# The last norm's inverse root: from a GpSimd power to a ScalarE square root and a VectorE reciprocal

**Profiler page.** One profiled execution on the slowest core, in us unless ns is written; L12 is line 12 of the kernel. 1 busy time (PEld: TensorE's weight loads), 2 busy tenths in 40 slices (PEclk: granted clock), 3 DMA queues, 4 the chain that ended last, 5 costly groups with the idle time before them and its releaser, 6 DMA issues.

```text
span 500.1 us, 5171 instructions; the slowest of 8 cores (486.8 to 500.1 us)
## 1 busy us (share of the span) xinstructions
PE 389.0 (78%) x1871; PEld 250.7 (50%) x1871; DVE 319.4 (64%) x554; ACT 213.1 (43%) x296; POOL 123.3 (25%) x163
## 2 busy tenths in 40 slices
PE   5799998999879989989999989899961333454670
PEld 4678765766537757656566875675641000011020
DVE  2857438797786878877886865614475994243332
ACT  3477247766655655566887465211312100000001
POOL 5024721011301000000000010002148778782000
PEclk9799997999999689999999989999986567759567
DMA  8999999999999999999999949969739999999800
GB/s 204 322 333 303 343 344 339 337 312 331 331 339 343 341 303 345 348 336 343 337 332 334 349 165 290 333 250 281 261 119 294 330 336 321 306 337 310 299 36 10
DMA packets 28569, 147.87 MB, mean 296 GB/s; under 512 B 3432, under 2 KB 3464, under 8 KB 17664
## 3 DMA queue, kind: packets, MB, share of 16 engines
q1 hardware_dynamic: 13968, 95.73, 57.3%
q0 software_dynamic: 14192, 51.12, 31.3%
q10 hardware_dynamic: 384, 0.70, 0.5%
HBM read 147.40 MB, written 0.13 MB: 295 GB/s over the span
## 4 chain that ended last, share of the span: by engine, by line
PE 33%; DMA 23%; issue 15%; POOL 11%; DVE 9%; ACT 6%; SPq 1%; DVEq 0%; POOLq 0%; ACTq 0%
PE bank L575 18%; DMA sb_raw<-stream 16%; POOL sb_tile L1814 10%; DMA sb_tile<-peer_v,sb_expert 5%; DVE sb_lo L1260 4%; PE bank L792 3%; ACT sb_hi L949 3%; PE bank L750 2%; DMA sb_ada<-ada_wT 2%; PE bank L546 2%; PE bank L681 1%; DVE sb_ada_junk L1229 1%; PE bank L812 1%; PE bank L602 1%; PE bank L695 1%
## 5 line engine op out<-in xcount | busy, mean ns | idle before, releaser
L1260 DVE TENSOR_TENSOR sb_lo<-sb_raw,sb_hi 128x2048 fp32r<-128x2048 f32 (+2 forms) x65 | 144.6, 2241 | 27.5 <-ACT sb_hi L949 27.2
L949 ACT ACTIVATE sb_hi<-sb_raw 128x2048 fp32r<-128x2048 f32 (+2 forms) x65 | 120.7, 1877 | 33.6 <-DMA sb_raw<-stream 33.6
L923 PE MATMUL bank<-sb_tile,sb_spread 128*32 128x512 f32 x128 | 43.4, 863 | 62.0 <-DMA sb_tile<-peer_v,sb_expert 61.9
L1664 DVE CUSTOM_DVE_ANT_0 sb_dot_junk<-sb_tile,sb_h_rep 128x1024 bf16<-128x1024 f32 x32 | 38.9, 1226 | 47.3 <-DMA sb_tile<-peer_u,sb_expert 47.1
L923 PEld LDWEIGHTS bank<-sb_tile,sb_spread 128*32 128x32 f32 x128 | 5.9, 129 | 96.6 <-issue 55.6
L1769 POOL DMA_DIRECT2D sb_ada<-ada_wT x32 | 17.4, 544 | 137.1 <-DVE sb_mod L1229 137.1
L1229 DVE CUSTOM_DVE_ANT_0 sb_ada_junk<-sb_ada,sb_c_rows 128x1024 bf16<-128x1024 f32 x32 | 38.6, 1227 | 8.6 <-DMA sb_ada<-ada_wT 7.9
L1717 POOL TENSOR_TENSOR sb_stat<-sb_stat 128x1 f32<-128x1 f32 (+3 forms) x13 | 12.6, 975 | 126.7 <-DVE sb_stat L1275 126.7
L575 PE MATMUL bank<-sb_hi,sb_xnT_hi 128*96 128x512 f32 (+3 forms) x96 | 38.7, 406 | 2.2 <-DVE sb_xnT_lo L1324 1.3
L1814 POOL DMA_INDIRECT sb_tile<-peer_u,sb_expert x32 | 34.9, 1090 | 20.8 <-DVE sb_expert L1645 12.5
L575 PE MATMUL bank<-sb_hi,sb_xnT_lo 128*96 128x512 f32 (+3 forms) x96 | 37.3, 391 | 0.0
(11 more groups left out here) (360 smaller groups left out, 687.9 us busy)
## 6 DMA issues: line engine op xcount, KB each, us to landing
sb_raw<-stream SPq DMA_DIRECT2D x84, 1024.0 KB, 19.4
sb_ada<-ada_wT POOLq DMA_DIRECT2D x32, 512.0 KB, 10.2
sb_raw<-stream SPq DMA_DIRECT2D x4, 576.0 KB, 17.2
sb_raw<-stream SPq DMA_DIRECT2D x2, 768.0 KB, 18.8
sb_ctx<-ctx SPq DMA_DIRECT2D x1, 1024.0 KB, 25.4
sb_keys_T<-keys_T SPq DMA_DIRECT2D x1, 1024.0 KB, 16.4
sb_xB<-x ACTq DMA_DIRECT2D x1, 512.0 KB, 6.1
sb_xA<-x SPq DMA_DIRECT2D x1, 512.0 KB, 5.9
```

The costliest lines, as they stand in the source:

```text
L923: ins = e.matmul(acc[h][g * OWN:(g + 1) * OWN, :], spread[:, k, :], tile[:, h * 512:(h + 1) * 512], start=k < HB, stop=k >= N_PICKS - HB)
L949: e.activation(hi_flat(i), raw_flat(i), ACT.Copy).then_inc(hi_done, 1)
L1260: e.tensor_tensor(lo_flat(i), raw_flat(i), hi_flat(i).bitcast(F32), ALU.subtract).then_inc(lo_done, 1)
L1664: e.tensor_tensor_reduce(dot_junk[k % 2], tile, h2_rep, 1.0, 0.0, ALU.mult, ALU.add, dots[:, k:k + 1]).then_inc(*u_dotted.inc(k))
```

**Timings so far.**

| | us |
| --- | --- |
| median of 3 runs | 497.37 (496.3 to 504.85) |
| the profiled execution's own time | 501.89 |
| its span on the slowest core (core 7) | 500.1 |
| spans of the other cores | 486.8 to 494.9 |
| busy, slowest core: PE, DVE, ACT, POOL | 389.0, 319.4, 213.1, 123.3 |

**Reference program.**

```python
def peer(...):                    # 128 experts for each token
    ...
    u_e = u[experts]
    v_e = v[experts]
    a = jax.nn.gelu(jnp.einsum('td,thkd->thk', xb, u_e).astype(jnp.float32), approximate=False)
    return jnp.einsum('thk,thkd->td', (g * a).astype(xb.dtype), v_e)

def rmsnorm_2(x, g):
    xf = x.astype(jnp.float32)
    y = xf * lax.rsqrt(jnp.mean(xf * xf, axis=-1, keepdims=True) + EPS)
    return (y * g.astype(jnp.float32)).astype(x.dtype)

    # the end of the second block
    x = x + g2 * peer(h2, ...)
    return rmsnorm_2(x, final_g)
```

**Modification.** The last norm no longer uses the GpSimd helper. VectorE makes mean + eps, ScalarE takes its square root into a column of its own, VectorE takes the reciprocal and scales. GpSimd's program ends with the issue of the last gather. After the last Gelu, ScalarE also takes one square root of an old statistic, whose result nobody reads: it stands ahead of the two squares.

```diff
--- before.py
+++ after.py
@@ -301,7 +301,8 @@
                                           ("mid", 0), ("mid", 1), ("mix", 0), ("peer", 0), ("peer", 1), ("end", 0), ("end", 1)])
         mean_done = Events(sem("mean_done"))
         rms_done = Events(sem("rms_done"), [("x", 0), ("x", 1), ("kv", 0), ("kv", 1), ("ql", 0), ("od", 0), ("ffn", 0),
-                                            ("ctx", 0), ("ctx", 1), ("mid", 0), ("mix", 0), ("peer", 0), ("end", 0)])
+                                            ("ctx", 0), ("ctx", 1), ("mid", 0), ("mix", 0), ("peer", 0)])
+        end_mean, end_rooted = Events(sem("end_mean"), [()]), Events(sem("end_rooted"), [()])
         act_scaled = Events(sem("act_scaled"), [("x", 0), ("x", 1), ("ffn",), ("ctx",), ("mix",), ("peer",)])
         dve_scaled = Events(sem("dve_scaled"), [("x", 0), ("x", 1), ("ffn",), ("ctx",), ("mix",), ("peer",)])
         hi_out = Events(sem("hi_out"))
@@ -382,6 +383,7 @@
         for s, n in rms_done.number:
             rms[s, n] = tuple(stat_col(DIFF_H if s == "od" else 1) for _ in range(3))
         mid_half, peer_half, end_half = stat_col(2), stat_col(2), stat_col(2)
+        end_total, end_root, x_root = stat_col(), stat_col(), stat_col()
         posf, lam_s, lam_e, lam_neg = stat_col(NT), stat_col(2), stat_col(2), stat_col()
         att_nmax, att_tot, att_invs = ([stat_col(2) for _ in range(4)] for _ in range(3))
         minus_lam_inv = stat_col(DIFF_H)
@@ -1203,9 +1205,12 @@
                 c = slice(RUNS[r].start, RUNS[r].stop)
                 act.wait_ge(*u_dotted.at(RUNS[r][-1]))
                 e.activation(act_w[:, c], dots[:, c], ACT.Gelu).then_inc(*u_gelu.inc(r))
+            e.activation(x_root, rms["x", 0][1], ACT.Sqrt)
             for h in range(2):
                 c = slice(h * 512, (h + 1) * 512)
                 square("end", h, xs_ffn[OWN_T, c], xA[OWN_T, c], [x_added.at("end", h)], end_half[OWN_T, h:h + 1])
+            act.wait_ge(*end_mean.at())
+            e.activation(end_root[OWN_T, :], end_total[OWN_T, :], ACT.Sqrt).then_inc(*end_rooted.inc())
             for h in range(2):
                 act.wait_ge(*normed.at(h))
                 e.dma_start(out[:, h * 512:(h + 1) * 512], xA[OWN_T, h * 512:(h + 1) * 512]).then_inc(out_stored, 16)
@@ -1698,14 +1703,15 @@
                 e.tensor_tensor(xA[OWN_T, c], psum("end", h)[OWN_T, :], xA[OWN_T, c], ALU.add).then_inc(*x_added.inc("end", h))
             for h in range(2):
                 dve.wait_ge(*squared.at("end", h))
-            total = rms["end", 0][0][OWN_T, :]
+            total = end_total[OWN_T, :]
             own(e.tensor_tensor(total, end_half[OWN_T, 0:1], end_half[OWN_T, 1:2], ALU.add))
-            mean_of("end", 0, D, OWN_T)
+            e.tensor_scalar(total, total, 1.0 / D, EPS, ALU.mult, ALU.add).then_inc(*end_mean.inc())
             dve.wait_ge(final_g_in, 16)
-            dve.wait_ge(*rms_done.at("end", 0))
+            dve.wait_ge(*end_rooted.at())
+            own(e.reciprocal(total, end_root[OWN_T, :]))
             for h in range(2):
                 c = slice(h * 512, (h + 1) * 512)
-                e.scalar_tensor_tensor(xA[OWN_T, c], xA[OWN_T, c], rms["end", 0][2][OWN_T, :], final_g[:, c], ALU.mult, ALU.mult).then_inc(*normed.inc(h))
+                e.scalar_tensor_tensor(xA[OWN_T, c], xA[OWN_T, c], total, final_g[:, c], ALU.mult, ALU.mult).then_inc(*normed.inc(h))
 
         def pool_program(e):
             pool = Waits(e)
@@ -1812,7 +1818,6 @@
                     was, k_was = GATHERS[n - TILES]
                     pool.wait_ge(*(u_dotted if was == "u" else v_summed).at(k_was))
                 e.indirect_dma_start(tiles[i], None, a["peer_" + w], bass.IndirectOffsetOnAxis(ap=expert[:, k:k + 1], axis=0)).then_inc(tile_in[i], 16)
-            inverse_rms("end", 0, OWN_T)
 
         def sync_program(e):
             sp = Waits(e)
```

**Effect.** Faster: a run takes 1.2% less time than it did.

The median is 492.29 us over 6 runs (488.92 to 497.99), and 502.51 us for the kernel before over its own 6 (496.3 to 505.24). Some of those runs had one die disturbed; the ratio leaves them out and is 0.9881, with a 95% interval of 0.984 to 0.9923. By the ratio that is 4 to 8 us less; between the two medians of six it is 10.2 us.

A forecast was written before the change was run, and what follows sets the result against it. The prediction took GpSimd's closing drain, not the arithmetic, to bound the very end. Gains of 5.1 us from the drain and 0.1 from the arithmetic took 497.4 to 492.2; it predicted 492.3 us, range 490.0 to 496.5.

The forecast's parts named there:

- What sets the end: Kernel's end: GpSimd's 9.12 us drain after the power closes it; without the power, 500.1 becomes about 495.0, a gain of 5.1.
- The sum: Whole kernel: gains of 5.1 us at the drain and 0.1 in the arithmetic, 5.2 in all, take 497.4 to 492.2.
- That a drain begun behind the last gather's issue would be over by 463: GpSimd's end: last gather issued by 453.9, so a drain of 9 us starting there is over by about 463.
- a fallback: GpSimd's end: even if the drain waits for the last gathered rows, used until near 485, it is over before 494.7.
- The strongest rival: Kernel's end: the drain's end hangs on the stores' landing, 5.1 us after it; no gain, 497.3 us; no separate chance given.
- The arithmetic: Last norm: VectorE's 0.77 us wait for the power becomes 0.65 us of small operations and handovers, a gain of 0.1 us.
- the three handovers: Last norm, between the small ScalarE and VectorE operations: about 0.1 us each, within the 0.65 us.
- The table load: ScalarE after the last Gelu: square root's 1.28 us load falls in an almost 10 us wait; further loads around squares, 2.6 us.
- The chances: Whole kernel's time: faster by over 2% 0.04, within 2% 0.94, slower by over 2% 0.02.

**Why the mechanism held, and which steps of the prediction failed.**

**What sets the end: held, and it is the main cause.** In the kernel before, GpSimd raised the last mean to a power, and its closing drain, 9.12 us long and begun only with that power, ended the kernel about 5.1 us after the stores had landed. The forecast was that this would go, and it did. From the first product with the gate row to the end, a stretch that I call the tail, it was 13.9 to 14.0 us on every core before and 8.5 to 8.6 after. With the new arithmetic kept and one idle GpSimd power put at the old moment, it was 13.9 to 14.0 us again on six of the 8 cores and 14.3 on two, and the time was back at that of the kernel before (ratio 0.9977, 0.9942 to 1.0011). With the old arithmetic kept and a drain put behind the gathers, it was 8.8 to 9.2 us, and the ratio was 0.9891 (0.9845 to 0.9937); the change itself has 0.9881 (0.984 to 0.9923).

**The sum: its start was the term that failed.** The sum started from 497.4 us, the median of three runs of the kernel before, took off 5.1 for the drain and 0.1 for the arithmetic, and came to 492.2, forecast as 492.3. The medians of six runs fell from 502.51 to 492.29, by 10.2 us, twice the forecast gain. The gain's own terms were near: the tail fell by 5.3 to 5.5 us, about 5.15 from the drain and 0.24 from the arithmetic. The start was mis-sized: 497.4 lay 5.1 us under the median of all six runs, and 19 later runs of the same kernel had a median of 502.58. So it is luck that the measured 492.29 met the forecast: from 502.51 the same sum gives 497.3, above the whole range (490.0 to 496.5). What made up the other 4.8 us of the fall stays open. They lie outside the tail as the two profiled executions show it; ahead of it the cores of one execution differ by up to 13 us. The ratio, with 4 to 8 us less, covers the tail's gain.

**That a drain begun behind the last gather's issue would be over by 463: wrong.** On core 7 GpSimd had issued its last gather by 453.6, and the drain ended at 486.3. It ended 4.2 us after TensorE got the last gathered rows (482.06). The forecast had a fallback, that the drain might wait for the gathers and still be done before ScalarE, and this is what happened: it was done 5.3 us before the stores had landed, and 5.2 to 5.9 us before on the 8 cores. The gain rests on that margin: by these numbers the drain would set the end again if the chain from the last gathered rows to the stores were made shorter by more than that.

**What the 9 us are: left open by the forecast.** The first drain of GpSimd after the gathers has 9.1 us if it begins when they have landed, whether at the last mean or 4.6 us earlier (9.103 to 9.105 us in both). The power of 0.57 us lies in them, so about 8.5 us are the drain's own. A second drain behind a power has 0.68 us, 0.57 of them the power's. Whether the gathers are the reason or any first drain of GpSimd costs this was not tried. Why only 4.2 us are left after the landing when the drain is in the queue before it was not tried; part of the price may be paid while the rows are still on their way.

**The strongest rival, that the drain's end hangs on the stores: refuted.** It had come 5.1 us after the stores on all 8 cores, so the trace before could not tell a length of its own from a wait for them. With the idle power 4.6 us earlier the drain's end came 0.7 us after ScalarE's, and in the changed kernel 5.3 us before it.

**The arithmetic: right in sign, too small.** The forecast was 0.65 us in place of 0.77, a gain of 0.1. Measured, the root and the reciprocal take 0.53 us from the end of the mean to the scaling, a gain of 0.24. The two operations were as forecast (0.20 and 0.15 us); the three handovers of about 0.1 us each were the term of the sum that was mis-sized: 0.04 us to ScalarE, 0.10 back to VectorE and 0.04 to the scaling, 0.18 in all.

**The table load: held.** It was to pass in the wait after the last Gelu, without a second one around the squares. It stands at 476.02 and takes 1.28 us, and ScalarE then still waits 8.3 us. Without the idle root ahead of the squares the tail grew by 0.9 us, so this one instruction, whose result nobody reads, is worth more than the arithmetic.

**The chances.** I gave 94% to "within 2%", and the gain of 1.2% by the ratio lies there. The direction was much surer than that figure says by itself: the tail fell by 5.3 to 5.5 us on all 8 cores, against a spread of 0.1 us between cores.

The Trainium skill, "VectorE: DVE Perf Modes", section "The DRAIN you can't avoid", tells of drains in a program's preamble and postamble that take about 12 ns on all five engines. Whether the closing drains here are of that kind is not shown: ScalarE's 8 ns agree, GpSimd's 9,117 ns do not, and here the measurement decides.

**What to carry to other kernels.**

Look at when each engine's queue is free at the end, and not only at when the result is stored: GpSimd, which had issued the gathers, owed a closing drain of 9 us here, and one small operation late in its program put more than 5 us of it behind the result. Let such an engine finish early by giving its last small operation to others, or put a drain in its idle time, which gained as much here within the intervals. When an activation function is used for the first time on the last chain, call it once on anything in the wait ahead of it.

**What the runs showed of the hardware that was not expected.**

- GpSimd's first drain after 64 indirect gathers, begun with a power when they had landed, has 9.1 us (9.103 to 9.120 on the cores of three kernels), about 8.5 of them behind the power; the next one, with the same power of 0.57 us, has 0.68.
- A drain's record can take in the engine's last work. In the changed kernel VectorE's starts at 488.4 with its two scalings (1.40 us from 488.35) and has 1.44 us, so it ends within 0.1 us of them. ScalarE's had 8 ns, SyncE's 87 to 124.
- A drain that stands in the queue while gathers are under way ended 4.2 us after the last of them had let TensorE go (4.19 to 4.23 us on the six cores of the changed kernel where TensorE waited for it).
- ScalarE's table load (1.28 us) does not wait for the input of the operation that needs it: it began 0.4 us before that input was made. So the load that stood on the chain cost 0.9 us of its 1.28.
